# Splitting a projection's next weights in three pieces between the row steps

## What was changed

The split of chunk c + 1 goes in three pieces, of 3, 3 and 2 of the 8 row tiles of the weights, into the row steps 0, 1 and 2 of chunk c. On ScalarE a piece of the high half stands between the square root and the high half of the row; on VectorE the piece of the low half stands between the row's second product and its low half. In v chunks the pieces stand at the step's end. Only the last piece reports the weights as ready. The first chunk of a block is still split whole. DMA loads keep their places, under a step of their own named "load". All four blocks are written out in place of the loop.

```diff
 def blocks(eng, body):
-    body(0, 1)
-    with eng.Fori(1, BLOCKS - 1) as b:
-        body(b, b + 1)
-    body(BLOCKS - 1, None)
+    for b in range(BLOCKS):
+        body(b, b + 1 if b + 1 < BLOCKS else None)
...
             if r == 0 and c + 1 < NCH:
-                yield "weights", b, c + 1, 0
+                yield "load", b, c + 1, 0
...
                     yield "transpose", following, 0, 1
+                    yield "load", following, 0, 0
                     yield "weights", following, 0, 0
...
+BANKS_M = 4
+PIECES = (slice(0, 3), slice(3, 6), slice(6, KT))
...
-            def split_weights(b, c):
+            def split_weights(b, c, ks=slice(0, KT)):
...
-                act.activation(w_hi[s][:], raw[s][:], ACT.Copy).then_inc(w_hi_ready, 1)
+                act.activation(w_hi[s][:, ks, :], raw[s][:, ks, :], ACT.Copy).then_inc(w_hi_ready, 1)
...
                     act.activation(rh[:], ssh[:], ACT.Sqrt, scale=1.0 / HD, bias=eps[:]).then_inc(rmsh_ready, 1)
+                    if r < len(PIECES):
+                        split_weights(b, c + 1, PIECES[r])
                     act.wait_ge(gained, n + 1)
...
-            def split_weights(b, c):
-                s = w_slot(c)
-                dve.wait_ge(w_hi_ready, b * NCH + c + 1)
-                dve.tensor_tensor(w_lo[s][:], raw[s][:], w_hi[s][:].bitcast(F32), ALU.subtract).then_inc(w_ready, 1)
+            def split_weights(b, c, piece=None):
+                s, ks = w_slot(c), slice(0, KT) if piece is None else PIECES[piece]
+                dve.wait_ge(w_hi_ready, hi_pieces(b, c) + 1 + (piece or 0))
+                done = dve.tensor_tensor(w_lo[s][:, ks, :], raw[s][:, ks, :], w_hi[s][:, ks, :].bitcast(F32), ALU.subtract)
+                if ks.stop == KT:
+                    done.then_inc(w_ready, 1)
...
                     dve.tensor_tensor(by_head(nat[:, s, :]), by_head(square[:]), g, ALU.mult).then_inc(gained, 1)
+                    if r < len(PIECES):
+                        split_weights(b, c + 1, r)
                     dve.wait_ge(hi_ready, 6 * tiles_before(b) + c * n_tiles(b) + r + 1)
```

More of the change, by code:

```diff
@@ L236, in step_mod @@
 def step_mod(b, c, r, n):
-    first = 0 if isinstance(b, int) and b == 0 else NCH * (TILES0 - TILES)
-    return (first + c * n_tiles(b) + r) % n
+    return step_no(b, c, r) % n
 def step_half(b, c, r):
@@ L274, in block_steps, with hi_pieces @@
                     yield "transposed", following, 0, 2
+BANKS_M = 4
+PIECES = (slice(0, 3), slice(3, 6), slice(6, KT))
+def hi_pieces(b, c):
+    return b * (1 + len(PIECES) * (NCH - 1)) + (0 if c == 0 else 1 + len(PIECES) * (c - 1))
 def projection(nc, t, sems):
@@ L306, in projection @@
         ps_x = [ctx.enter_context(nc.psum_tensor(f"p_psx{i}", [P, KT, P], F32)) for i in range(2)]
-        ps_m = [ctx.enter_context(nc.psum_tensor(f"p_psm{i}", [P, 512], F32)) for i in range(4)]
+        ps_m = [ctx.enter_context(nc.psum_tensor(f"p_psm{i}", [P, 512], F32)) for i in range(BANKS_M)]
         consts_in, ident0, ident_ready = sems("p_consts_in"), sems("p_ident0"), sems("p_ident_ready")
@@ L412, in body @@
                 for what, blk, c, r in block_steps(b, following):
-                    if what == "weights":
+                    if what == "load":
                         if c + 1 < NCH:
@@ L474, in project @@
                 s = step_mod(b, c, r, 2)
-                bank = ps_m[step_mod(b, c, r, 4)]
+                bank = ps_m[step_mod(b, c, r, BANKS_M)]
                 act.wait_ge(projected, step_no(b, c, r) + 1)
@@ L626, in project @@
                     pe.wait_ge(hT_ready, tile_no(b, r) + 1)
-                if not (isinstance(b, int) and b == 0 and c == 0 and r < 4):
-                    pe.wait_ge(staged, step_no(b, c, r) - 3)
+                if step_no(b, c, r) >= BANKS_M:
+                    pe.wait_ge(staged, step_no(b, c, r) - BANKS_M + 1)
                 rows = slice(r * P, (r + 1) * P)
```

## What the kernel has to compute

```python
h = modulate(rms_norm(x), sh1, sc1)
proj = h @ w_in                 # 1024 -> 256 (u) + 3*768 (q, k, v) + 12 (f)
...
q = rms_norm(q) * q_gain        # per head of 64
k = rms_norm(k) * k_gain
logf = jax.nn.log_sigmoid(f_logit.astype(jnp.float32) + b_f.astype(jnp.float32))
```

## Baseline

| what | value |
|---|---|
| median of 3 runs | 3401.59 us (3396.4 to 3405.72) |
| the profiled execution: own time / span of its trace | 3400.01 us / 3398.5 us |
| TensorE matmul busy, whole span | 3110.7 us (92%) |
| VectorE busy, whole span | 2067.9 us (61%) |
| ScalarE busy, whole span | 1523.0 us (45%) |
| first and last start of a projection matmul | 67.6 us and 590.2 us |
| weight split, ScalarE: 28 of median length | 2759 ns |
| weight split, VectorE: 28 of median length | 3358 ns |

### Its profile

One profiled execution on the slowest core, in us unless ns is written; L12 is line 12 of the kernel. 1 busy time (PEld: TensorE's weight loads), 2 busy tenths in 40 slices (PEclk: granted clock), 3 DMA queues, 4 the chain that ended last, 5 costly groups with the idle time before them and its releaser, 6 DMA issues. The chain is left out here.

```text
span 3398.5 us, 49285 instructions
## 1 busy us (share of the span) xinstructions
PE 3110.7 (92%) x17260; PEld 2670.4 (79%) x17260; DVE 2067.9 (61%) x3437; ACT 1523.0 (45%) x2561; POOL 259.6 (8%) x263
## 2 busy tenths in 40 slices
PE   4999999568599999999698899999999999999997
PEld 2999999145478888888487799899899888888886
DVE  3655764534179898988466455655655655565554
ACT  2344443023288888888222433334344333333331
POOL 0000000111112111112000000100100100020001
PEclk7999999689699999999899999999999999999999
DMA  5567565899634343330777533533533522353221
GB/s 195 195 218 246 195 231 187 250 288 327 184 95 118 94 112 100 106 97 12 222 223 215 176 130 123 198 123 126 195 124 132 207 99 99 99 178 107 98 99 50
DMA packets 373361, 532.83 MB, mean 157 GB/s; under 512 B 25489, under 2 KB 305561, under 8 KB 366554
## 3 DMA queue, kind: packets, MB, share of 16 engines
q1 hardware_dynamic: 361421, 487.37, 45.2%
q0 software_dynamic: 11808, 43.79, 3.6%
HBM read 410.69 MB, written 107.95 MB: 153 GB/s over the span
## 5 line engine op out<-in xcount | busy, mean ns | idle before, releaser
L2319 PE MATMUL c_psu<-c_hT,c_up_hi 128*128 128x384 f32 (+1 forms) x2560 | 707.5, 357 | 18.5 <-ACTq L2213 18.3
L2319 PEld LDWEIGHTS c_psu<-c_hT,c_up_hi 128*128 128x128 f32 x2560 | 472.0, 188 | 63.0 <-issue 19.6
L2264 DVE TENSOR_TENSOR c_ff<-c_ff,c_psd 128x512 f32<-128x512 f32 x544 | 369.8, 686 | 243.9 <-PE c_psd L2332 241.5
L2319 PE MATMUL c_psu<-c_hT,c_up_lo 128*128 128x384 f32 (+1 forms) x1280 | 457.0, 357 | 0.0
L2205 ACT ACTIVATE c_relu<-c_psu 128x384 f32<-128x384 f32 (+1 forms) x160 | 85.3, 533 | 803.5 <-PE c_psu L2319 803.4
L2332 PE MATMUL c_psd<-c_dn_hi,c_a_hi 128*128 128x512 f32 x1088 | 423.9, 390 | 4.5 <-DVE c_ff L2264 4.5
L2332 PE MATMUL c_psd<-c_dn_hi,c_a_lo 128*128 128x512 f32 x1088 | 424.9, 391 | 0.0
L2332 PE MATMUL c_psd<-c_dn_lo,c_a_hi 128*128 128x512 f32 x1088 | 424.6, 390 | 0.0
L632 PE MATMUL p_psm<-p_whi,p_hT_hi 128*128 128x384 f32 (+1 forms) x952 | 322.6, 339 | 17.3 <-DVE p_wlo L525 10.2
L632 PE MATMUL p_psm<-p_whi,p_hT_lo 128*128 128x384 f32 (+1 forms) x952 | 316.6, 333 | 0.0
L632 PE MATMUL p_psm<-p_wlo,p_hT_hi 128*128 128x384 f32 (+1 forms) x952 | 312.6, 328 | 0.0
(11 more groups left out here) (231 smaller groups left out, 5342.3 us busy)
## 6 DMA issues: line engine op xcount, KB each, us to landing
c_up_raw<-in_w_up_dram SPq DMA_DIRECT2D x80, 1024.0 KB
c_dn_raw<-in_w_down_dram SPq DMA_DIRECT2D x80, 1024.0 KB
p_raw<-in_w_in_dram SPq DMA_DIRECT2D x24, 1536.0 KB, 7.5
s_krows<-in_cache_k_dram SPq DMA_DIRECT2D x16, 1536.0 KB, 6.9
s_vrows<-in_cache_v_dram POOLq DMA_DIRECT2D x16, 1536.0 KB, 7.7
o_wm<-in_w_mod_dram SPq DMA_DIRECT2D x16, 1024.0 KB, 7.4
q_split<-p_split SPq DMA_DIRECT2D x34, 384.0 KB, 2.3
k_split<-p_split SPq DMA_DIRECT2D x34, 384.0 KB, 2.4
```

The costliest lines, as they stand in the source:

```text
L2264: dve.tensor_tensor(out, out, ps_d[bank_of(u, p, wide)][:], ALU.add).then_inc(dn_free, 1)
L2319: done = pe.matmul(ps_u[g][:, 0:rows], w[p][:, k, f], x[:, k, 0:rows], start=begin, stop=end)
```

## Expected

TensorE was taken to set the projection's pace but to wait on lagging VectorE and ScalarE; 10 us of weight waits, 4 of other waits and 3 of clock gave 17 us less, 3384.5 us, range 3374 to 3397.

## On the chip

The kernel after takes 3373.59 us (median of 4 runs, 3368.67 to 3377.34) against 3402.3 us before (median of 4 runs, 3396.4 to 3405.72).

What follows compares the result with a forecast made beforehand.

Steps and rivals of the forecast that it cites:

- the idle time in front of the matmuls: TensorE's waits in the projection for weights, free banks and partly normalized rows, put at 20.5 us in all.
- 4.05 us for a row with a piece: Estimated ScalarE and VectorE time for a q or k row containing a piece; a chunk takes 15.5 us, under TensorE's 16.7.
- the last piece, due only after the third row: The 2/8 piece of the weights, 0.84 us, should end just before TensorE finishes the chunk's fourth row.
- the start of block 0 keeps a gap of some 5 us: At block 0's start TensorE still waits some 5 us, since chunk 1's weights now wait for row 2.
- the written-out blocks count as nothing: Writing out the four blocks in place of the loop was given no gain in the forecast.
- 10 us of waits for weights: TensorE's six projection waits for the low half of the next chunk's weights, 10.2 us, should go, saving 10 us.
- 4 us of other waits: About 4 us saved from TensorE's other projection waits, for banks not yet freed by row steps and for normalized rows.
- 3 us of clock: Where the projection's clock fell to 0.95, 1.6 us was lost each time; perhaps twice saved, counted as 3 us.
- The way to the other side: Pieces miss the holes, rows grow to 4.7 us, TensorE waits about 1.5 us at 24 chunk boundaries; slower had chance 0.08.

## Afterwards

### Why the prediction was right in its mechanism and short in its size

The forecast was 17 us less, 3384.5 us with a range of 3374 to 3397; measured were 28.7 us less, 3373.59 us. The direction and the mechanism held; the sum of what goes was too small, because it took the idle time in front of the matmuls for all that TensorE loses by its waits. That the median lies below the range, by 0.4 us, and not just inside it is chance: its four runs spread from 3368.67 to 3377.34 us. That 17 us were too few is not: the projection alone became 23.8 us shorter.

**The main cause.** ScalarE and VectorE take turns on the rows of a q or k chunk. With the undivided split between two rows they needed 19.1 us from one split to the next; TensorE needs 16.8 us, and it was left waiting for weights and for free banks. With the pieces inside the rows a chunk takes them no longer than TensorE, and ScalarE waits for TensorE at 48 of 68 rows. TensorE's idle time in front of its weight loads fell from 24.0 to 5.5 us. The runs show that it is the place. The same three pieces at the end of each row made the kernel slower than before, 1.0113 times; the whole split in one piece inside row 0, with the weights' load issued one store earlier, gained almost the same, 0.9937 times. The pieces with the loop left in gave 0.9928, the written-out blocks alone 0.9989 with an interval that includes no change.

**What was right.** The forecast of 4.05 us for a row with a piece: VectorE's operations of such a row, from its sum to the end of its low half, now take about 4.0 us, inside TensorE's 4.2. That the last piece, due only after the third row, comes just before TensorE finishes the fourth: it does, by about half a microsecond, and after block 0 no matmul waits for weights. The margin is thin. That the start of block 0 keeps a gap of some 5 us: on the row of weight loads it is 2.48 + 2.79 us, where it was 1.89 + 4.65. That the written-out blocks count as nothing: within the measurement, yes.

**The step that failed.** The forecast summed 10 us of waits for weights, 4 us of other waits and 3 us of clock. The waits were mis-sized, and in this pair of executions the clock too.
- The waits: their sum was taken from the idle time in front of the matmuls, 20.5 us, and 14 of it were to go. On that row 5.3 us are left, so 15.2 went, close to the forecast. But that row counts too little. In front of the weight loads, which TensorE does before the matmuls, the single waits add up to 24.0 us before and 5.5 after: 18.5 us went. The matmul row counts each wait some 0.3 us short (1.58 against 1.89 us at 278.6 us, 1.96 against 2.27 at 297.7).
- The clock: two falls of 1.6 us were counted. In the profiled execution of before, three windows of 6 us behind a wait had a mean granted clock of 0.55, 0.72 and 0.72, a loss of 2.7 + 1.7 + 1.7 = 6.1 us; after, the clock is 1.00 from 100 us to the end of the projection. But not all of this goes with the waits. With the blocks written out and the same waits left in, at nearly the same lengths, only the first of the three falls came, a loss of 2.8 us. Whether the loop or chance made the other two is open: there is one trace of each.

Together 24.6 us in this pair of executions, against the 23.8 us by which the projection's matmuls became shorter; with the matmul row's 15.2 us the sum would be 21.3.

**What stays open.** The other 7.5 us between the two profiled spans lie outside the projection: 2875.9 us before and 2868.4 after. In the five further kernels this rest was 2866.7 to 2871.4 us, in slower ones too, so it does not follow the projection; the profiled execution of before stands apart. The four runs of before, with a median of 3402.3 us, were somewhat slower than later ones of the same kernel: 19 have a median of 3397.46 and 7 more one of 3395.3. The pieces with the loop, timed beside the 19, gained 25.5 us, which is nearer to the projection's share. Why the first runs were slower is not known.

**The way to the other side** that the forecast named, a row of 4.7 us and waits at the chunk boundaries, ending near 3417 us, was not what this change did, but it is real. With the pieces at the row's end a row took 5.22 us, TensorE waited 43.7 us for weights, and the time was 3436.85 us.

**What the pieces do that one split does not.** The undivided split in row 0, with the load left behind that row's store, took 3408.19 us. It holds row 0 back and lets rows 1 to 3 follow closely, 3.36 us apart, so the store of row 1 is issued 2.9 us behind a 1.5 MB load and frees its buffer only 7 us later, and VectorE waited 39.2 us for stores; with the load one store earlier VectorE has no such wait left and the time is 3374.96 us. The Trainium skill, "DMA: Bandwidth & Descriptors", section "Queues, rings and completion order", says that on each DMA engine descriptors are consumed in ring order; the two runs fit this, since only the order of issue differs between them. The pieces keep the rows 4.2 us apart, and in the kernel after VectorE's waits for stores come to 10.0 us, which the slack absorbs.

### What to carry to other kernels

When two engines alternate over small operations, each has idle time between its turns. Work that neither is waiting for belongs in those turns, issued so that both engines' parts overlap with the other's; at the end of the row the same work stands in series with the waits. Compare the alternating engines' period with the matmul engine's, over a whole chunk with all its buffer waits. To size TensorE's waits, read the idle time in front of its weight loads, not only in front of its matmuls. After such a shift, look at which store now has to leave earlier and what load stands ahead of it in the queue.

### What the runs showed of the hardware that was not expected

- The granted clock fell behind short waits, but not by their length alone. Before, waits of 1.96 us (at 297.7 us) and 1.77 us (at 543.1 us) in front of the matmuls were followed by 6 us at a mean of 0.72, a mixture of the levels 1.2 and 2.4 GHz: behind the first the matmuls came 0.32 us apart until 301.3 us and 0.17 to 0.18 us apart from there. One of 1.97 us (at 421.3 us) was followed by 1.00. With the blocks written out, two waits of 1.78 us (at 297.5 and 542.8 us) were followed by 1.00, and after the whole change the wait of 2.48 us at 98.7 us was too. These are lines of before, and then the one of after:

```profile
98.00:104.00 6.00, 5.54 (x19) 5.57 (x20) 1.11 (x2) 0.58 (x2) 0.55 0.51 194
298.00:304.00 6.00, 6.00 (x27) 6.00 (x27) 1.11 (x2) 0.76 (x2) 0.72 0.50 189
421.00:427.00 6.00, 5.75 (x33) 5.75 (x34) 1.12 (x2) 0.47 (x1) 1.00 0.59 226
543.00:549.00 6.00, 5.90 (x25) 5.90 (x26) 1.11 (x2) 0.47 (x1) 0.72 0.57 211
```

```profile
98.00:104.00 6.00, 5.26 (x30) 5.26 (x31) 0.56 (x1) 0.47 (x1) 1.00 0.77 269
```

- A piece on VectorE costs 0.95 us for 768 elements a partition and 1.35 us for 1152, 1.04 ns an element and about 0.15 us fixed; the whole of 3072 took 3.36. Three pieces therefore cost 0.3 us more than one split. The Trainium skill, "VectorE: DVE Perf Modes", section "The TRN2 errata", says that such operations pay a fixed cost per instruction; this agrees.
